# Four blocks of the second head pair's scores issued ahead of the first pair's third statistic in a gated linear attention stage

### Which function is being tuned?

```python
def gla_block(q, k, v, logg, s0):
    C = q.shape[2]
    b = jnp.cumsum(logg, axis=2)
    causal = jnp.tril(jnp.ones((C, C), dtype=bool))
    diff = b[:, :, :, None, :] - b[:, :, None, :, :]
    decay = jnp.exp(jnp.where(causal[None, None, :, :, None], diff, -jnp.inf))
    att = jnp.einsum('bhtk,bhsk,bhtsk->bhts', q, k, decay)
    o = jnp.einsum('bhts,bhsv->bhtv', att, v) + jnp.einsum('bhtk,bhkv->bhtv', q * jnp.exp(b), s0)
    b_last = b[:, :, -1:, :]
    s1 = jnp.exp(b_last[:, :, 0, :])[..., None] * s0 + jnp.einsum('bhsk,bhsv->bhkv', k * jnp.exp(b_last - b), v)
    return o, s1
...
    o = rmsnorm(o, norm_g) * jax.nn.silu(gog.reshape(B, L, GLA_HEADS, GLA_DV))
```

### Which lines change?

`gla_att` is split: the block scores take a range of blocks, and the sample scores become `gla_att_samples`. `gla_stats` takes the list of spans. For the second pair the order on TensorE becomes: statistics of spans 0 and 1, scores of blocks 0 to 3, statistic of span 2, scores of blocks 4 to 7, sample scores. The waits of `gla_att` are put before each half. The first pair's order, and every other engine's stream, stay as they were.

```diff
-                def gla_att(j):
+                def gla_att(j, blocks):
 
                     b = GLA_BANKS[j]
                     qk_ready.wait(pe, l, 4 * j + 1)
...
-                    for n in range(NCH):
+                    for n in blocks:
                         for i in range(NSUB):
...
-                    att_mm.send(mm)
+                    if n == NCH - 1:
+                        att_mm.send(mm)
+
+                def gla_att_samples(j):
+                    b = GLA_BANKS[j]
                     if j:
                         ds_out.wait(pe, l, 3)
...
-                def gla_stats(j):
+                def gla_stats(j, spans):
                     b = GLA_BANKS[j]
-                    for i, (c0, c1) in enumerate(OSPAN):
+                    for i in spans:
+                        c0, c1 = OSPAN[i]
...
-                gla_att(0)
+                gla_att(0, range(NCH))
+                gla_att_samples(0)
                 gla_keys(0)
...
-                gla_stats(0)
-                gla_att(1)
+                gla_stats(0, (0, 1))
+                gla_att(1, range(NCH // 2))
+                gla_stats(0, (2,))
+                gla_att(1, range(NCH // 2, NCH))
+                gla_att_samples(1)
                 gla_keys(1)
                 gla_states(1)
                 gla_sample_states(1)
                 gla_out(1)
-                gla_stats(1)
+                gla_stats(1, (0, 1, 2))
```

### What did one profiled run look like?

How to read it: one execution, slowest core, us unless ns; L and a number is a source line. 1 busy time by engine, 2 the same in 40 slices (tenths; PEclk the granted TensorE clock), 3 DMA queues, 4 the chain that set the end, 5 groups by cost and what they waited for, 6 DMA issues and landing times.

```text
span 2621.0 us, 42163 instructions
## 1 busy us (share of the span) xinstructions
PE 2520.5 (96%) x17044; PEld 2356.8 (90%) x17044; DVE 1522.2 (58%) x2623; ACT 1073.1 (41%) x1823; POOL 384.3 (15%) x160
## 2 busy tenths in 40 slices
PE   6999999999898999999999999999999899999998
PEld 3899999999877889999998999999988688999997
DVE  5746647534853773654677365466356538647374
ACT  5433424432543542432454244244235526425253
POOL 0020020332111002020200201112312010110203
PEclk8999999999899999999999999999999999999999
DMA  6443424221420242443434344232216111312222
GB/s 248 140 146 116 166 84 161 97 94 57 141 87 26 97 156 96 143 145 104 147 105 151 108 143 139 89 105 95 81 33 193 34 49 49 105 57 86 91 73 98
DMA packets 83566, 283.84 MB, mean 108 GB/s; under 512 B 9936, under 2 KB 14960, under 8 KB 82864
## 3 DMA queue, kind: packets, MB, share of 16 engines
q1 hardware_dynamic: 76976, 263.80, 29.8%
q10 hardware_dynamic: 6400, 17.37, 2.3%
HBM read 274.68 MB, written 6.46 MB: 107 GB/s over the span
## 4 chain that ended last, share of the span: by engine, by line
PE 86%; DVE 7%; issue 3%; ACT 2%; DMA 1%; SPq 0%; ACTq 0%; DVEq 0%
PE bank L1137 13%; PE bank L1139 12%; PE bank L1138 12%; PE bank L1099 12%; PE bank L1100 12%; PE bank L1101 12%; PE bank L1109 2%; DMA araw<-in_wada 1%; PE bank L1389 1%; DVE t_lo L1777 1%; PE bank L1357 1%; PE bank L1640 1%; PE bank L1359 1%; PE bank L1358 1%; PE bank L1611 1%
## 5 line engine op out<-in xcount | busy, mean ns | idle before, releaser
L1137 PE MATMUL bank<-t_hi,w_hi 128*128 128x320 f32 x2400 | 751.2, 313 | 16.0 <-ACT g L730 9.0
L1139 PE MATMUL bank<-t_hi,w_lo 128*128 128x320 f32 x2400 | 743.1, 310 | 0.0
L1138 PE MATMUL bank<-t_lo,w_hi 128*128 128x320 f32 x2400 | 742.7, 309 | 0.0
L522 POOL TENSOR_TENSOR w_lo<-raw,w_hi 128x1024 fp32r<-128x1024 f32 x156 | 384.1, 2467 | 2205.3 <-ACT w_hi L541 2205.3
L1137 PEld LDWEIGHTS bank<-t_hi,w_hi 128*128 128x128 f32 x2400 | 452.3, 188 | 71.3 <-issue 64.0
L1138 PEld LDWEIGHTS bank<-t_lo,w_hi 128*128 128x128 f32 x2400 | 452.0, 188 | 0.0
L1139 PEld LDWEIGHTS bank<-t_hi,w_lo 128*128 128x128 f32 x2400 | 451.8, 188 | 0.0
L1099 PE MATMUL bank<-h_hi,w_hi 128*128 128x320 f32 x1408 | 436.7, 310 | 0.9 <-DVE h_lo L2090 0.9
L1101 PE MATMUL bank<-h_hi,w_lo 128*128 128x320 f32 x1408 | 435.1, 309 | 0.0
L1100 PE MATMUL bank<-h_lo,w_hi 128*128 128x320 f32 x1408 | 435.0, 309 | 0.0
L541 ACT CAST w_hi<-raw 128x1024 fp32r<-128x1024 f32 x176 | 183.8, 1048 | 325.0 <-PE bank L1101 269.5
(11 more groups left out here) (280 smaller groups left out, 4016.9 us busy)
## 6 DMA issues: line engine op xcount, KB each, us to landing
raw<-in_wmain SPq DMA_DIRECT2D x336, 512.0 KB, 3.6
araw<-in_wada SPq DMA_DIRECT2D x144, 512.0 KB, 4.5
x<-in_xT SPq DMA_DIRECT2D x1, 2560.0 KB, 15.0
pk_t<-in_pastkT SPq DMA_DIRECT2D x10, 256.0 KB, 4.0
pv<-in_pastv SPq DMA_DIRECT2D x10, 256.0 KB, 4.7
s_s<-in_s ACTq DMA_DIRECT2D x4, 512.0 KB, 5.2
glas<-s_s ACTq DMA_DIRECT2D x4, 512.0 KB, 3.6
uk_t<-in_ukT ACTq DMA_DIRECT2D x2, 1024.0 KB, 6.2
```

The lines of the kernel that those rows point to most:

```text
L522: pool.tensor_tensor(w_lo[slot][:], raw[slot % 2][:].rearrange("p (c m) -> p c m", m=P), w_hi[slot][:].bitcast(F32), ALU.subtract).then_in ...
L1137: pe.matmul(out, hi, t_hi[i][:, c, :], start=first and c == 0, stop=False, skip_group_check=True)
L1138: pe.matmul(out, hi, t_lo[i][:, c, :], start=False, stop=False, skip_group_check=True)
L1139: mm = pe.matmul(out, lo, t_hi[i][:, c, :], start=False, stop=(c == 3), skip_group_check=True)
```

### How fast was the old version?

| what | value |
|---|---|
| median of three runs (lowest to highest) | 2621.52 us (2620.77 to 2622.70) |
| profiled execution, its own time / its span | 2623.08 / 2621.0 us |
| mean granted TensorE clock | 0.985 |
| TensorE matmul busy | 2520.5 us, 96% of the span |
| VectorE / ScalarE busy | 1522.2 us (58%) / 1073.1 us (41%) |
| chain that ended last, TensorE's share | 86% |
| TensorE idle before the statistics, ended by `s_s` L2268 | 6.0 us in 2 times (one in each layer) |
| of the chain, 655 to 700 us: score matmuls L1389 | 14.9% |

### What was expected?

TensorE bounds the kernel, 96% busy, with VectorE ending last after the change. Outputs 3.7 and 2.8 us sooner sum to 6.5 us, less 2 us for the clock, giving 2617.0 us, range 2614.2 to 2620.0.

### What happened to the run time?

The kernel needs nearly the same time, 0.15% more.

The changed kernel takes 2625.39 us (median of 20 runs, 2621.00 to 2631.38) against 2621.49 us for the kernel before (20 runs, 2620.05 to 2624.59). The ratio is 1.0015 with a 95% interval of 1.0009 to 1.0022: slower by 3.9 us, and not faster as I forecast.

What follows compares the result with a forecast made beforehand.

Steps and rivals of the forecast that it cites:

- That TensorE's wait before the third statistic goes and the block states follow: TensorE, 6.0 us in two waits: scores end about 3 us earlier in each layer, and the block states follow.
- That VectorE ends last then, and that its chain keeps its lengths: VectorE, from the first pair's norm over masking, low parts and state carry to the outputs: ends last; norm does not move.
- The sum for VectorE's chain as it stood: Outputs start 3.7 us sooner in the first layer, 2.8 us in the second; 6.5 us in all.
- The clock, for which I took back 2 us: TensorE's pauses before block states and carry: the slow 1.2 GHz stretch may reach into the outputs; 2 us taken back.
- My strongest case against myself, the slow level wholly on the outputs, 2626 us: Outputs' 5.5 us at most double in each layer: 4.5 us worse, 2626 us; slower was given 0.03.

### Why was the prediction wrong?

I had forecast 2617.0 us: the outputs (`gla_out`) would start 3.7 and 2.8 us sooner in the two layers, less 2 us for the clock. The kernel took 2625.39 us. That lies within 0.2% of the kernel before, to which I gave 0.59, but on the slower side and for a reason that I had not foreseen, so no credit is due for it.

- **That TensorE's wait before the third statistic goes and the block states follow: right.** TensorE's idle time at the first pair's statistics fell from 6.0 to 0.8 us, and the block states started 5.6 us sooner in the first layer and 1.9 us sooner in the second, counted from the first pair's first statistic, with which the stage begins. I had put the end of the second pair's scores about 3 us sooner in each layer; it came 5.1 us sooner in the first, where the scores now ran at a granted clock of 1.00 in place of 0.50, and 1.9 us in the second.
- **That VectorE ends last then, and that its chain keeps its lengths: the first half was right, the second is the step that failed.** The chain was norm, masking, low parts (five subtractions of latent tiles), state carry, outputs. My sum took VectorE's waits out of it and left the low parts at the 3.8 us of the old trace. They took 7.9 us or more in each layer. ScalarE, freed early by the same change, cast two weight tiles early, and that let GpSimd's two subtractions start while the low parts ran. A low part, a subtraction of VectorE with both inputs in SBUF, which takes 0.82 us, stood until GpSimd's instruction of about 2.4 to 2.9 us was over, and took up to 2.97 us. Two of the five were caught in each layer, so the carry came 4.1 us later in the first layer and 4.3 us later in the second than where nothing blocked, and TensorE waited 4.92 and 3.48 us for it ahead of the outputs. This is the main cause: with GpSimd's subtractions alone held until the low parts were done, and ScalarE's casts left early, the kernel took 2616.54 us, 0.9977 of the kernel before. The Trainium skill has this on the page "SBUF — State Buffer", section "Who interferes with whom": a VectorE instruction with two SBUF inputs contends with a GpSimd instruction that reads SBUF, for a shared pair of ports that acts as an exclusive lock. The trace agrees: a low part took 2.73 us from start to end and ended 0.68 us behind its rival, while the carry, which reads one SBUF tensor and a PSUM bank, kept its 0.35 us an instruction beside GpSimd. My prediction followed ScalarE as far as its copies of the keys and not to the casts behind them. The old trace held a sign, too: one of VectorE's products took 1.72 us beside GpSimd, and the next of the same size 0.82 us.
- **The sum for VectorE's chain as it stood: right.** With the weight work (ScalarE's casts and GpSimd's subtractions) held back the outputs started 19.65 us behind the first statistic in both layers, against 23.44 and 22.57 us before: 3.8 and 2.9 us sooner, where I had 3.7 and 2.8. (The sum has 1.4 us where its own rows give 1.5, from 685.1 to 686.57; nothing hangs on it.) At the first query projection, behind the outputs, 5.6 us of the 6.7 were left, since TensorE waited about 0.5 us for VectorE there in each layer; the time fell by 5.3 us to 2616.5 us.
- **The clock, for which I took back 2 us: right in kind, too small for the pause that came.** With the pause ahead of the outputs mostly filled by spare matmuls, the blocked low parts unchanged, the kernel took 2621.97 us; the 1.2 GHz stretch on the outputs cost 3.4 us. It is a consequence of the blocking: with the weight work held back the pause shrank to 0.70 and 0.82 us and the outputs ran at 2.4 GHz (granted clock 1.00). So without the blocking the 2 us would have been nothing, and that this case came to 2616.5 us, near my 2617.0, is partly luck: it lost about 1 us to the query projections' wait, which I did not have.
- **My strongest case against myself, the slow level wholly on the outputs, 2626 us: nearly the time, for the wrong reason.** The clock alone does not make the kernel slower than before: its 3.4 us are less than the 5.3 us that the earlier scores gained with the weight work held back. The blocking, with the clock held up by spare matmuls, left the kernel at 2621.97 us, 5.5 us above the one with the weight work held back. Both together (8.9 us) outweigh the gain.

### What carries over to other kernels?

When a change frees an engine, follow every instruction of its stream that is now released early, and what those release in turn, up to engines that the change does not touch; ask what they will run beside. VectorE work with two SBUF inputs that lies on the path and GpSimd work that reads SBUF should be kept apart by a wait or by order: holding the weight work behind the low parts, or running the carry ahead of them, turned this change from 3.9 us slower into 5.3 and 5.7 us faster than the kernel before (2616.50 and 2616.06 us). A reorder can be worth nothing alone and much with another: the carry ahead of the low parts gave 2622.11 us without the split scores and 2616.06 us with them.

### What was not expected of the hardware?

- One GpSimd subtraction of 128 x 1024 made a VectorE subtraction of 128 x 640 take 2.73 to 2.97 us in place of 0.82 us, and the next low part lost to the next GpSimd instruction again (5.63 us for two). That GpSimd instruction, which started while the first low part was under way, took 2.94 us in place of 2.36. ScalarE's casts of the same weights cost a low part beside them nothing (2.29 us for three).
- After a pause the clock did not fall at once: in the second layer TensorE stood for 3.48 us, ran its first output matmuls at 2.4 GHz, and the granted clock fell only about 1.4 us after work had begun again (0.68 from 1979 to 1980 us, 0.54 from 1980 to 1983 us). In another execution of the same kernel TensorE stood for 3.45 us at that place, and the outputs behind it took 5.58 us at a granted clock of 1.00. Four spare matmuls in the pause held the clock at 1.00.
